# Late keys behind the front's fourth slab, and one block for opening and loop

### What does this kernel compute?

```python
def decoder_layer(x, shift_prev, wkv0, conv_buf, ssm0, lp, chunked):
    mix, st = time_mix(x, shift_prev, wkv0, conv_buf, ssm0, lp, chunked)   # RWKV-7 and gated-delta branches, gates, w_out
    x1 = layer_norm(DN_ALPHA * x + mix, lp['ln1_g'], lp['ln1_b'])
    ff = peer_ffn(x1, lp['peer_wq'], lp['peer_subkeys'], lp['peer_u'], lp['peer_v'])
    return layer_norm(DN_ALPHA * x1 + ff, lp['ln2_g'], lp['ln2_b']), st

def gdn_branch(p, conv_buf, S0, lp, chunked):
...     # q, k, v by a causal convolution of 4 taps and silu; q and k by l2norm; chunked recurrence; times silu(z)

def peer_ffn(x, wq, subkeys, u_tab, v_tab):
...     # queries, scores, top 16 of each half, top 16 of the pairs, softmax: 128 experts and gates of a token
        hpre = jnp.einsum('tkd,td->tk', u_tab[e_b], x_b)
        return jnp.einsum('tk,tkd->td', g_b * jax.nn.gelu(hpre, approximate=False), v_tab[e_b])
```

### Which lines change?

In the opening's front the two slabs of the late keys come behind slab 4 of the gates instead of slab 8, and all that stands behind them in the order of issue is renumbered (`later`, `LATE_AT`). The block `opening` is gone: its streams are merged with those of the loop in one block, and `after_opening` gives the waits that the end of the block stood for to the streams that need them. The z groups 1 to 3 are issued in six halves with numbers between 0.65 and 4.65, so between the first tokens on TensorE; `unit_queries` (the norm of the late queries) in two halves at 0.2 and 1.2 on VectorE; the first V rows, the store of the queries and that of z at tokens 6.5 to 11 on GpSimd's queue. The recurrence of the second group begins at 4.5 instead of 3.0.

```diff
              choose=75.1, fin=90.6)
 for _g in range(4):
     _F_AT[f"s{_g}"], _F_AT[f"se{_g}"] = 74.7 + 4.4 * _g, 75.0 + 4.4 * _g
-BEGINS = (-160.0, 3.0, 118.0, 244.0)
+BEGINS = (-160.0, 4.5, 118.0, 244.0)
 STRETCH = (1.0, 1.0, 1.0, 1.07)
-CHOOSE_PACE = (0.55, 0.58, 0.78, 0.78, 1.2)
+CHOOSE_PACE = (0.55, 0.55, 0.78, 0.78, 1.2)
 RECUR_SPAN = 31.0
 BONUS_AT = 3.2
 SLOTS = 3
...
         m["chosen"] = 0
         small_buffers(m)
         opening_buffers(m, Space(arena, late.at, bottom))
-        opening(m)
         running_buffers(m, Space(arena, late.at, ARENA - NFIN * (P + NS)))
         running(m)
     return m
...
 
 def later(at):
 
-    return at + (0.0 if at < 50.5 else 9.0 if at < 54.4 else 18.0)
+    return at + (0.0 if at < 42.7 else 9.0 if at < 54.4 else 18.0)
 
 
 def stretched(n, at):
...
 
 
 LATE = "kqzv"
-LATE_AT = dict(k=50.6, q=63.4, v=107.0, z=123.7)
+LATE_AT = dict(k=42.7, q=63.4, v=107.0, z=123.7)
 LATE_CT = dict(k=2.25, q=2.25, v=2.25, z=2.25)
 LATE_ROW = dict(q=0, k=4, v=8, z=12)
-SEQUENCE = [("f", i) for i in range(8)] + [("k", 0), ("k", 1), ("f", 8), ("f", 9), ("q", 0), ("q", 1)] + [("f", i) for i in range(10, 16)] + [
+SEQUENCE = [("f", i) for i in range(4)] + [("k", 0), ("k", 1)] + [("f", i) for i in range(4, 10)] + [("q", 0), ("q", 1)] + [("f", i) for i in range(10, 16)] + [
     ("keys", 0)] + [("f", i) for i in range(16, NSLAB)] + [("v", 0), ("v", 1), ("z", 0), ("z", 1)]
 LATE_UNITS = [(g, ct) for g in ("k", "q", "kn", "qn", "v", "c", "z") for ct in range(4)]
 ONCE = 2
...
 
 def arrived(m, eng, n):
 
+    if n == 1:
+        after_opening(m, eng)
     if n:
         eng.wait_ge(m["sem"]("fin_in"), 16 * (n + FIRST_FIN - 1))
         eng.wait_ge(m["sem"]("x1_saved"), 16 * SAVES * n)
+
+
+def after_opening(m, eng):
+
+    sem = m["sem"]
+    m["fs"].wait(eng, 1, "resid", 0)
+    eng.wait_ge(sem("b_out"), taken(late_number("z", 3)))
+    eng.wait_ge(sem("b_unit"), 2)
+    eng.wait_ge(sem("b_spilled_gk"), 16 * (NT - 1))
+    for name in ("gq", "gv"):
+        eng.wait_ge(sem("b_spilled_" + name), 16 * (NT - 2))
+    eng.wait_ge(sem("tails_saved"), 64)
 
 
 def level_banks(base, l):
...
     pool.wait_ge(sem("x1_saved"), 16 * SAVES)
     for k in range(RU):
         gather_u(m, pool, k)
+    yield QUERIES_OUT
     pool.wait_ge(sem("b_unit"), 2)
     spill("gq", lb["conv"]["q"], 2)
+    yield Z_OUT
     pool.wait_ge(sem("b_out"), taken(late_number("z", 3)))
     spill("z", lb["raw"][1][:, :, 3:], 2)
-    pool.wait_ge(sem("b_spilled_gk"), 16 * (NT - 1))
-    for name in ("gq", "gv"):
-        pool.wait_ge(sem("b_spilled_" + name), 16 * (NT - 2))
-    pool.wait_ge(sem("s_wkv_out"), 32)
-    pool.wait_ge(sem("s_ssm_out"), 64)
 
 
 def sample_dve(m, dve):
...
 
     def project_late(g):
         for ct in range(4):
-            yield late_at(g, ct)
+            if g != "z" or ct == 0:
+                yield late_at(g, ct)
             for h in range(2):
+                if g == "z" and ct:
+                    yield Z_AT + Z_STEP * (2 * ct - 2 + h)
                 number = slab_number(0, h, g)
+                once, arrival, arrived_at = slab_place(m, number)
+                weights = ring[number % SLOTS] if once is None else once
                 if ct == 0:
-                    _, arrival, arrived_at = slab_place(m, number)
                     pe.wait_ge(arrival, arrived_at)
                 if h == 0:
                     free(g, ct)
                 for k in range(4):
-                    mm = pe.matmul(ps[:, bank(g, ct), 0:NL_], ring[number % SLOTS][:, k, ct * P:(ct + 1) * P], m["xT"][:, 4 * h + k, P:NP],
+                    mm = pe.matmul(ps[:, bank(g, ct), 0:NL_], weights[:, k, ct * P:(ct + 1) * P], m["xT"][:, 4 * h + k, P:NP],
                                    start=(h == 0 and k == 0), stop=(h == 1 and k == 3))
             mm.then_inc(done, 1)
             if (g, ct) == ("z", 0):
...
     def take(g):
         raw, row = raws[g], LATE_ROW[g]
         for ct in range(4):
-            yield late_at(g, ct) + LATE_CT[g] * 0.95
+            yield late_at(g, ct) + LATE_CT[g] * 0.95 if g != "z" or ct == 0 else Z_AT + Z_STEP * (2 * ct - 0.5)
             if ct == 0:
                 if g == "q":
                     act.wait_ge(sem("s_wkv_out"), 32)
...
 
     def squares(g, c):
         conv = lb["conv"][g]
-        yield late_at(g, 4) + 2.4
+        yield max(late_at(g, 4) + 2.4, begins(0) + 62.0)
         act.wait_ge(sem("b_conv"), 4 * c)
         act.activation(conv, conv, ACT.Silu).then_inc(sem("b_silu"), 1)
         act.wait_ge(sem("b_silu"), c)
...
     sem, st, conv, sq = m["sem"], m["front_steps"], m["lb"]["conv"]["q"], m["lb"]["sq"]["q"]
     first = shaped(m["finbuf"], [NFIN, P])
     for half in range(2):
+        yield UNITS_AT[half]
         h = slice(2 * half, 2 * half + 2)
         dve.wait_ge(sem("b_out"), taken(late_number("qn", 2 * half + 1)))
         st.link(dve.reciprocal(sq[:, h], sq[:, h]))
...
-def opening(m):
...
-    with nc.Block() as block:
...
+def spills(m):
...
+def spill_sp(m, sp):
...
+def first_parts_sp(m, sp):
+
+    yield -0.5
+    sp.wait_ge(m["sem"]("x1_saved"), 16 * SAVES)
+    sp.wait_ge(m["sem"]("e_zeroed"), 2)
+    for k in (0, GROUP):
+        load_parts(m, sp, k)
+    sp.wait_ge(m["sem"]("spilled"), m["spills"])
...
 
 
 def clear_small(m, dve):
+    yield -1.0
     e, sem = m["small"], m["sem"]
     zeroed, st = sem("e_zeroed"), m["front_steps"]
     dve.memset(e["hz"], 0.0).then_inc(zeroed, 1)
...
             sp.dma_start(xp[p0:p0 + c, g % 2], m["a"]["x1_parts"][q, k:k + c, h * 512:(h + 1) * 512]).then_inc(m["sem"](f"e_xp{g % 2}"), 16)
 
 
-V_FIRST = [(RU, 0), (RU, 1), (RU, 2)] + [(RU + i // 2, i) for i in range(3, 12)]
+V_FIRST = [(8, i) for i in range(4)] + [(9 + (i - 4) // 3, i) for i in range(4, 12)]
+QUERIES_OUT, Z_OUT = 6.5, 7.5
+Z_AT, Z_STEP, UNITS_AT = 0.65, 0.8, (0.2, 1.2)
 
 
 def experts_pool(m, pool):
...
             if s == 0:
                 if 0 < n < NT:
                     pe.wait_ge(sem("e_ff"), n)
+                elif n == 0:
+                    pe.wait_ge(sem("b_out"), taken(late_number("z", 3)))
                 begin(n)
         r, b = s // BATCH, acc(n)
         for c in range(BATCH):
...
 
     yield -1.0
     pe.wait_ge(sem("e_zeroed"), 3)
+    pe.wait_ge(sem("sel_taken"), 2)
     for k in range(T):
         n, s = where(k)
         if n < NT and s == TURN[n]:
...
 
     nc, sem = m["nc"], m["sem"]
     later = range(1, NT)
+    ready, d = sem("r_ready"), front(m, 0)
+    spills(m)
     with nc.Block() as block:
         @block.sync
         def _(sp):
-            in_turn(experts_sp(m, sp), *(s(m, sp, n) for n in later for s in (fin_sp, front_sp, store_sp) if (s, n) != (fin_sp, 1)), states_sp(m, sp), rows_sp(m, sp))
+            spill_sp(m, sp)
+            in_turn(front_sp(m, sp, 0), store_sp(m, sp, 0), late_sp(m, sp), first_parts_sp(m, sp),
+                    experts_sp(m, sp), *(s(m, sp, n) for n in later for s in (fin_sp, front_sp, store_sp) if (s, n) != (fin_sp, 1)), states_sp(m, sp), rows_sp(m, sp))
 
         @block.gpsimd
         def _(pool):
-            in_turn(experts_pool(m, pool))
+            pool.tensor_copy(m["identb"], const(m, "ident")).then_inc(ready, 1)
+            pool.tensor_copy(m["eyes"], const(m, "eye64").unsqueeze(1).to_broadcast([P, HR, 64])).then_inc(ready, 1)
+            in_turn(recur_r_pool(m, pool), sample_pool(m, pool), experts_pool(m, pool))
+            pool.wait_ge(sem("s_wkv_out"), 32)
+            pool.wait_ge(sem("s_ssm_out"), 64)
 
         @block.scalar
         def _(act):
-            in_turn(experts_act(m, act), *(s(m, act, n) for n in later for s in (recur_r_act, recur_g_act, front_act)),
+            act.wait_ge(ready, 7)
+            in_turn(recur_r_act(m, act, 0), recur_g_act(m, act, 0), front_act(m, act, 0), sample_act(m, act), late_act(m, act),
+                    choose_act(m, act, front_at(0, "choose"), d, 0),
+                    experts_act(m, act), *(s(m, act, n) for n in later for s in (recur_r_act, recur_g_act, front_act)),
                     *(choose_act(m, act, front_at(n, "choose"), front(m, n), n) for n in later),
                     states_act(m, act), rows_act(m, act), choose_act(m, act, SS + 3, front(m, NT - 1), NT))
 
         @block.vector
         def _(dve):
-            for k in ("recur_steps", "front_steps", "choose_steps"):
-                m[k] = Steps(dve, m[k].sem, m[k].n)
-            in_turn(experts_dve(m, dve), *(s(m, dve, n) for n in later for s in (recur_r_dve, recur_g_dve, front_dve)),
+            m["recur_steps"], m["front_steps"], m["choose_steps"] = (Steps(dve, sem(k)) for k in ("r_step", "f_step", "e_choose"))
+            dve.memset(m["ST"], 0.0).then_inc(ready, 1)
+            dve.memset(m["S"], 0.0).then_inc(ready, 1)
+            dve.memset(m["b0"]["TF"], 0.0).then_inc(ready, 1)
+            dve.tensor_copy(m["oS"][:, 0:4], m["G"][:, :, NP:T]).then_inc(ready, 1)
```

(27 more changed lines are left out.)

### What did one profiled run look like?

One profiled execution on the slowest core, in us unless ns is written; L12 is line 12 of the kernel. 1 busy time (PEld: TensorE's weight loads), 2 busy tenths in 40 slices (PEclk: granted clock), 3 DMA queues, 4 the chain that ended last, 5 costly groups with the idle time before them and its releaser, 6 DMA issues. The chain is left out here.

```text
span 2130.4 us, 32117 instructions
## 1 busy us (share of the span) xinstructions
PE 1617.8 (76%) x12821; PEld 963.6 (45%) x12821; DVE 1320.4 (62%) x2966; ACT 388.1 (18%) x725; POOL 1023.0 (48%) x1095
## 2 busy tenths in 40 slices
PE   7998889897998785599878655979876556656555
PEld 7887776764566552066655301656553001100000
DVE  4286268586554468875545677655457865776744
ACT  1332423241221012123301201322012001100001
POOL 0000030005555455665555566755555777777774
PEclk9999989997999996599999755999997555555555
DMA  9214286556999999999999999999999999999997
GB/s 251 76 50 138 101 207 196 195 176 248 342 387 406 403 401 408 370 373 399 405 404 401 398 404 378 376 405 390 404 400 405 393 391 407 406 406 403 406 407 285
DMA packets 253830, 713.61 MB, mean 335 GB/s; under 512 B 29179, under 2 KB 77782, under 8 KB 252778
## 3 DMA queue, kind: packets, MB, share of 16 engines
q0 software_dynamic: 152016, 554.47, 67.3%
q1 hardware_dynamic: 99016, 156.24, 21.1%
q10 hardware_dynamic: 2650, 0.85, 0.2%
HBM read 692.66 MB, written 18.91 MB: 334 GB/s over the span
## 5 line engine op out<-in xcount | busy, mean ns | idle before, releaser
L2577 DVE CUSTOM_DVE_ANT_0 arena<-arena,ps 128x1024 f32<-128x1024 f32 x520 | 634.6, 1220 | 519.8 <-PE ps L2641 265.0
L2478 POOL DMA_INDIRECT arena<-peer_u_dram,arena x520 | 502.9, 967 | 470.0 <-DVE arena L2577 377.8
L2525 POOL DMA_INDIRECT arena<-peer_v_dram,arena x520 | 491.0, 944 | 162.7 <-issue 151.0
L2641 PE MATMUL ps<-arena 48*128 48x512 bf16 x1040 | 261.6, 497 | 347.1 <-DVE arena L2577 334.8
L2672 PE MATMUL ps<-arena 128*32 128x512 f32 x2080 | 391.9, 837 | 35.3 <-DMA arena<-peer_v_dram,arena 35.1
L2641 PEld LDWEIGHTS ps<-arena 48*128 48x128 bf16 x1040 | 53.6, 97 | 654.9 <-DVE arena L2577 578.8
L1317 PE MATMUL ps<-arena 128*128 128x128 f32 (+1 forms) x2048 | 276.5, 293 | 26.4 <-DMA arena<-w_in_dram 13.1
L1317 PEld LDWEIGHTS ps<-arena 128*128 128x128 f32 x2048 | 255.8, 202 | 84.4 <-issue 64.3
L2621 ACT ACTIVATE arena<-arena 128x4 f32<-128x4 f32 x130 | 26.9, 207 | 916.0 <-DVE arena L2577 915.8
L1311 PE MATMUL ps<-arena 128*128 128x128 f32 (+1 forms) x1024 | 138.1, 292 | 18.5 <-DMA arena<-peer_wq_dram 8.1
L1311 PEld LDWEIGHTS ps<-arena 128*128 128x128 f32 x1024 | 127.2, 201 | 49.2 <-issue 37.6
(11 more groups left out here) (382 smaller groups left out, 1816.8 us busy)
## 6 DMA issues: line engine op xcount, KB each, us to landing
arena<-w_in_dram SPq DMA_DIRECT2D x40, 1024.0 KB, 10.6
arena<-peer_wq_dram SPq DMA_DIRECT2D x32, 1024.0 KB, 13.4
arena<-w_out_dram SPq DMA_DIRECT2D x16, 1024.0 KB, 9.3
arena<-w_in_dram SPq DMA_DIRECT2D x30, 512.0 KB, 4.0
arena<-peer_u_dram,arena POOLq DMA_INDIRECT x520
arena<-peer_v_dram,arena POOLq DMA_INDIRECT x520
arena<-w_branch_a_dram SPq DMA_DIRECT2D x8, 1024.0 KB, 9.4
arena<-w_branch_b_dram SPq DMA_DIRECT2D x8, 1024.0 KB, 9.4
```

The source lines that it names most:

```text
L2478: pool.indirect_dma_start(m["arena"][:, at:at + D], None, m["a"]["peer_u"][0], offsets(m, k)).then_inc(m["sem"](f"e_u{k % RU // UB}"), 16)
L2525: pool.indirect_dma_start(e["V"][j % RV], None, a["peer_v"][0], offsets(m, j)).then_inc(v_in[j % RV // BATCH], 16)
L2577: dve.tensor_tensor_reduce(u, u, ps[:, 0:2, :], 1.0, 0.0, ALU.mult, ALU.add, e["hp"][:, c:c + 1]).then_inc(sem("e_h"), 1)
L2641: mm = pe.matmul(ps[:, h, :], e["pick"][r, i:i + 1].to_broadcast([3 * GROUP, P]), e["xp"][r, g % 2, :], start=True, stop=True)
```

### What were the times without the change?

| what | value |
|---|---|
| time, median of 3 | 2135.64 us (2133.01 to 2136.71) |
| profiled execution | 2132.81 us, span 2130.4 us |
| PE busy | 1617.8 us (76%) |
| DVE busy | 1320.4 us (62%) |
| POOL busy | 1023.0 us (48%) |
| ACT busy | 388.1 us (18%) |
| moved by DMA | 713.61 MB, mean 335 GB/s |

### What happened to the run time?

Change in run time: +1.2%.

The changed kernel took 2157.58 us (median of 5 runs, 2156.13 to 2163.54); the kernel before took 2135.64 us beside it. The ratio is 1.0117, 95% interval 1.0099 to 1.0136: slower by about 25 us. The profiled execution took 2156.1 us with a span of 2153.8 us, 23.4 us more than before. Busy times hardly moved (PE 1617.9, DVE 1319.2, POOL 1023.2 us), so what grew is waiting.

A forecast was written before the change was run, and what follows sets the result against it. Transfers were taken to bound the kernel from about 555 us, TensorE's chain before that. 5.5 us from the front and 6.5 us from the seam make 12 us, from 2135.6 to about 2124 us, range 2114 to 2131 us.

The forecast's parts named there:

- the front: First place, the late keys' slabs before the first z group: 5 to 6 us kept, 5.5 us in the sum.
- the seam: Second place, from the first z group to the first tokens: 6 to 7 us of idle transfer time won, 6.5 summed.
- What bounds the kernel: Whole kernel: transfers bound it from about 555 us, share 0.98 or more later; before that TensorE's chain sets the pace.
- two waits of 8.5 us should go, 5 to 6 us kept: Front: TensorE's waits of 6.9 us for the late keys' slab and 1.6 us for a first branch's slab should go.
- the price, order on VectorE: Front: the keys' convolution (four times 2.35 us) precedes the samples' state updates, so TensorE's sums at 338 us may wait.
- the V gathers start 4 us earlier: Seam: with tokens starting behind the first z group, the V gathers start some 4 us earlier.
- token 6 comes 2 to 3 us earlier: Seam: despite norm and z halves between the tokens, token 6 comes 2 to 3 us before its old 516.5 us.
- The filled gap keeps TensorE's clock up: Seam: filling 7.3 us of idle TensorE keeps up its clock, which was 0.50 at 505 to 510 us.
- Idle transfer time of 16 us, 6 to 7 us of it won: Seam, 495 to 560 us: transfers idle for about 16 us, of which 6 to 7 us count as won.
- The way to a slower time: Seam: norm and recurrence delay the first selected experts' turn; 12 us lost, 5 added, about 2141 us; slower 0.05.

### Why was the prediction wrong?

The change was forecast to bring 12 us, 5.5 from the front and 6.5 from the seam, with 2124 us in a range of 2114 to 2131. It took 2157.6 us against 2135.6: 25 us slower by the ratio, 23.4 us in the profiled executions. The cause is the order of issue on single engines: work that others wait for was put behind other work, or behind a wait for something else, in three places. On GpSimd two stores that waited for their data held up the gathers: 9.6 us. On VectorE and TensorE the norm of the late queries and the z halves stood between the first tokens: 5.2 us, the two not parted. On VectorE the norm of the RWKV output stood behind the samples' updates, and the front (the stretch of weight slabs up to the first z group) lost 6.7 us. 2.0 us more lie ahead of the front, most likely scatter. These sizes are read from one profiled execution of each kernel; the medians give the same order, but larger steps for the seam: with its old order back in the merged kernel the ratio fell from 1.0117 to 1.0022, 20 us, where the traces have 15.1 us.

**What bounds the kernel** was right (a share of 0.98 or more in every later stretch holds for long windows; 1320 to 1340 us has 0.94). From token 16 to token 519 the changed kernel ran at the old pace, 19 to 27 us behind all the way; what was lost before the transfers were full was not given back. Taken as the highest share in the windows, 1.03, less the share of each window, over the 200 us from the first z group on, the transfers stood idle for 27.2 us before and 43.3 us after, 16.1 us more, which is close to the 14.7 us that the stretch from the first z group to the last token grew.

**The front: two waits of 8.5 us should go, 5 to 6 us kept.** The waits did shrink: the 6.9 us at the late keys went, and waiting for a gate or branch slab's DMA took 0.4 us instead of 1.6 us. The step that failed is the price, order on VectorE, put at 2.5 to 3.5 us of the 8.5: the front got 6.7 us longer. The prediction saw the keys' convolution go ahead of the samples' updates; it did not see that the shift of the numbers, which now begins at 42.7 instead of 50.5, also catches the norm of the RWKV output at 43.2 and moves it by 9, past the samples' updates at 46.6. VectorE waited for the samples' rows until 288.8 us, 3.2 us after the norm's input was ready, and then worked for 28.7 us on their updates and the convolution before the norm's first instruction. TensorE waited 16.6 us for the norm at the first branch's slab. (The updates were not packed up to 348 us either, as the prediction had it: VectorE stood idle for 4.35 us before 336.4 us in the kernel before.) With the norm alone put back the kernel took 2144.9 us, a ratio of 1.0049 to the kernel before, and the front was 8.4 us shorter than in the full change. It was then only 1.7 us shorter than before: waits of 4.4 us for a slab of the second branch and 1.7 us for VectorE came in, and 2.2 us for the first branch's slabs stayed, so even without the fault the front did not have 5.5 us to give.

**The seam: the V gathers start 4 us earlier.** This is the step that failed by most. Counted from the first z group they started 13.7 us later (45.6 us after it, 31.9 before). The prediction followed the tokens on TensorE and VectorE and has no term for GpSimd's own queue, though the change put two stores into it at 6.5 and 7.5. The first waits for the norm (12.3 us of idle GpSimd), the second for the last z group (10.2 us), and U rows 7 and 8 stand behind them; their buffers were free from 507.2 and 514.6 us on, and the gathers began at 515.4 and 528.5 us. With the stores at 9.5 and 11.5 and the V rows from 12 on, the kernel took 2143.3 us, and the stretch from the first z group to the last token fell from 1644.8 to 1635.2 us: 9.6 us of the loss are GpSimd's order. What cost the time there were the two U rows, for the second of which VectorE waited 10.3 us, and not the V gathers: these began just as late in that kernel, 45.7 us after the first z group, and still 41.3 us after it in the one with a stretch of 1629.9 us (the next paragraph). The Trainium skill says the same of the mechanism: in "PSUM — Partial Sum Buffer", under "Engine vs sequencer instructions", that the queues of ScalarE, VectorE and GpSimdE are strict FIFO, and in "DMA: Bandwidth & Descriptors", under "Anatomy of one DMA — SWDGE (gpsimd) path", that a wait for a semaphore happens on the sequencer that issues the transfer, not in the DMA engines. This trace agrees: between 501.2 and 526.6 us GpSimd issued one gather.

**The seam: token 6 comes 2 to 3 us earlier.** It came 1.6 us earlier after the first z group (41.0 us against 42.5), though 7.1 us later on the clock of the whole execution, so the count of the norm and the z halves was about right. (Its old place was not 516.5 us: the trace of the kernel before has its multiplication at 518.98 us.) It was read as a gain, though, where it was a loss beside what was to be had: VectorE waited 9.6 us for the rows of token 0, and the norm, which was ready, stood behind that token. With the stores late and the norm and three z halves ahead, the kernel took 2139.9 us and the stretch fell by another 5.2 us, to 1629.9 us, what it was before the change (1630.1 us). Nearly the same, 1629.7 us, came out with all of the old order kept inside the one block (2138.7 us).

**The filled gap keeps TensorE's clock up.** It did not. Before, the granted clock was 0.50 (the lower of the two levels, 1.2 GHz) from 505 to 525 us, after an idle 7.3 us. After, it was 0.50 at 495 to 505 us, when TensorE had stood idle for 2.4 and 6.5 us around the first spread, and again from 535 to 560 us, when it waited 12.9 us for VectorE, which waited for U rows. Over 490 to 580 us the mean fell from 0.85 to 0.75. With the norm and three z halves ahead and the stores late it was 0.79, with all of the old order in one block 0.81.

**Idle transfer time of 16 us, 6 to 7 us of it won.** Even the best order tried won none of it at the end. In the one block with the old order, token 7 came 7.8 us nearer to the first z group, the tokens from 50 to 290 mostly 2 to 5 us, and the last one 0.4 us. The windows show where most of the first part went: in the 40 us from the first z group's start on, the transfers were idle for 13.6 us instead of 19.9 us, and in the 160 us after that for 10.8 us instead of 7.3 us. Another 3 us of idle transfers come 800 to 1200 us after the first z group (9.4 us against 6.2 us), so that over the whole stretch they stood idle as long as before (40.4 and 40.0 us); what makes them is open. Whether the recurrence of the second group, which was moved from 3.0 to 4.5, or the second group's new pace of choosing experts (0.55 instead of 0.58) takes the gain back was not tried.

**The way to a slower time** that the prediction named, the norm and the recurrence between the first tokens, was there in part: the norm and the z halves were worth 5.2 us, the recurrence's share was not tried. It was priced at 2141 us and left out the two larger faults.

Open: the front's loss was 5.3 to 10.2 us in the five executions that had it, in which VectorE started on the samples' rows 21.0 to 23.1 us after the front's start; that the scatter comes from there is not shown, as the starts spread over 2.1 us and the losses over 4.9 us. The two kernels with the 1630 us at the seam measured about 4.6 us above the kernel before (intervals 1 to 8 us), where the last token in their profiled executions came 7.7 and 8.3 us later; both still have the front's fault. The front with its norm put back and the seam in its old order were never in one kernel, so whether the change can win anything at all is not known.

### What carries over to other kernels?

Where streams are merged by hand-given numbers, a shift of the numbers from a threshold on moves everything above it: list, engine by engine, each instruction that changes sides, and ask of each who waits for it and what it now waits behind. Walk the queue of the engine that issues the gathers as carefully as the one that computes; a store whose data comes late holds up every gather behind it. And put ready work of an engine ahead of its wait for memory, not behind it.

### What did the runs show of the hardware?

Small things only. A gather of 128 rows of U, one per partition, occupied GpSimd for 0.93 to 1.04 us in an unbroken run, mostly 0.94, with 0.30 us between two, so GpSimd filled its twelve V and six U buffers no faster than one each 1.24 us. And at the end of the first block 4.7 us lay between the last instruction (GpSimd's issue of the z store, which ended at 499.95 us) and the next block's first one (504.69 us); what they were spent on the profile does not show. Yet with this end taken away and the old order kept, the stretch to the last token was shorter by 0.4 us only.
